# Forgetting attention with a second product of scores that has the keys on the partitions, and row sums turned over as columns

**Profiler page.** One profiled execution on the slowest core, in us unless ns is written; L12 is line 12 of the kernel. 1 busy time (PEld: TensorE's weight loads), 2 busy tenths in 40 slices (PEclk: granted clock), 3 DMA queues, 4 the chain that ended last, 5 costly groups with the idle time before them and its releaser, 6 DMA issues. The chain is left out here.

```text
span 2928.1 us, 47656 instructions
## 1 busy us (share of the span) xinstructions
PE 2769.6 (95%) x19305; PEld 2634.5 (90%) x19305; DVE 1329.0 (45%) x2421; ACT 983.8 (34%) x1994; POOL 133.8 (5%) x107
## 2 busy tenths in 40 slices
PE   6999888899999999999999997889999999999997
PEld 5999767798999999999989996777989999999997
DVE  3236766616433333333461477665183333333335
ACT  4215755625222112211242266555251122111222
POOL 0000011102000000000010001111100000000000
PEclk8999999999999999999999999999999999999999
DMA  8200032132111111111323002221221111111121
GB/s 303 73 33 32 30 117 77 58 132 89 58 58 43 57 58 57 57 58 58 114 70 102 19 16 88 88 75 59 108 74 53 51 50 43 43 43 43 43 88 60
DMA packets 139500, 203.25 MB, mean 69 GB/s; under 512 B 8416, under 2 KB 94480, under 8 KB 138832
## 3 DMA queue, kind: packets, MB, share of 16 engines
q1 hardware_dynamic: 139360, 201.27, 20.1%
HBM read 170.45 MB, written 31.00 MB: 69 GB/s over the span
## 5 line engine op out<-in xcount | busy, mean ns | idle before, releaser
L1685 PE MATMUL ps<-hh,wh 128*128 128x352 f32 x2112 | 692.8, 328 | 15.1 <-DVE wl L1173 11.0
L1687 PE MATMUL ps<-hh,wl 128*128 128x352 f32 x2112 | 681.8, 323 | 0.0
L1686 PE MATMUL ps<-hl,wh 128*128 128x352 f32 x2112 | 680.2, 322 | 0.0
L1685 PE MATMUL ps<-uh,wh 128*128 128x352 f32 x1536 | 500.2, 326 | 4.1 <-DVE modn L1637 2.6
L1687 PE MATMUL ps<-uh,wl 128*128 128x352 f32 x1536 | 493.1, 321 | 0.0
L1686 PE MATMUL ps<-ul,wh 128*128 128x352 f32 x1536 | 493.1, 321 | 0.0
L1685 PEld LDWEIGHTS ps<-hh,wh 128*128 128x128 f32 x2112 | 398.5, 189 | 21.3 <-DVE wl L1173 11.0
L1686 PEld LDWEIGHTS ps<-hl,wh 128*128 128x128 f32 x2112 | 399.9, 189 | 1.3
L1687 PEld LDWEIGHTS ps<-hh,wl 128*128 128x128 f32 x2112 | 398.7, 189 | 0.0
L645 ACT ACTIVATE wh<-raw 128x2048 fp32r<-128x2048 f32 (+1 forms) x86 | 164.4, 1911 | 580.1 <-PE ps L2106 579.2
L1650 DVE TENSOR_TENSOR y<-ps,y 128x352 f32<-128x352 f32 x336 | 172.9, 522 | 351.9 <-PE ps L1687 351.6
(11 more groups left out here) (288 smaller groups left out, 4012.5 us busy)
## 6 DMA issues: line engine op xcount, KB each, us to landing
ada_v<-w_ada SPq DMA_DIRECT2D x32, 1024.0 KB, 6.3
raw<-w_up SPq DMA_DIRECT2D x32, 1024.0 KB, 5.3
raw<-w_down SPq DMA_DIRECT2D x32, 1024.0 KB, 5.0
raw<-w_in SPq DMA_DIRECT2D x12, 1024.0 KB, 7.0
x_kept<-xr SPq DMA_DIRECT2D x6, 1408.0 KB, 9.4
xf<-x_kept SPq DMA_DIRECT2D x2, 4224.0 KB, 13.2
x_kept<-xf SPq DMA_DIRECT2D x6, 1408.0 KB, 5.7
xr<-x_kept SPq DMA_DIRECT2D x2, 4224.0 KB, 13.6
```

Of the source, the lines that this page charges most:

```text
L1685: pe.matmul(out, w_hi, m_hi, start=start and k == 0, stop=False)
L1686: pe.matmul(out, w_hi, m_lo, start=False, stop=False)
L1687: return pe.matmul(out, w_lo, m_hi, start=False, stop=stop and k == nk - 1)
```

**Old kernel.**

| | before |
|---|---|
| median of 3 runs | 2927.61 us |
| profiled execution, its own time | 2929.84 us |
| span of its trace | 2928.1 us |
| TensorE matmul busy | 2769.6 us (95%) |
| VectorE busy | 1329.0 us (45%) |
| ScalarE busy | 983.8 us (34%) |
| GpSimd busy | 133.8 us (5%) |
| mean granted clock of TensorE | 0.983 |

**Task.**

```python
def fox_prompt(q, k, v, logf):
    F = jnp.cumsum(logf, axis=1)
    def block(args):          # 128 queries at a time
        qi, Fi, i = args
        s = jnp.einsum('bqhd,bkhd->bhqk', qi, k).astype(jnp.float32) * SCALE
        s = s + Fi[..., None] - Fk[:, :, None, :]
        s = jnp.where(kpos[None, :] <= qpos[:, None], s, -jnp.inf)
        p = jax.nn.softmax(s, axis=-1)
        return jnp.einsum('bhqk,bkhd->bqhd', p.astype(v.dtype), v)
...
    xp = xp + gt1 * rms_norm(jnp.dot(o, w_out[l]), g_post_mix[l])
```

**Modification.** The exponentials for the product with the values now come from a second product of scores, with the keys on the partitions (`key_scores`), so nothing is transposed. The first product of scores (`row_scores`) stays, one head ahead, only for the row maxima; their negatives are spread into one row of PSUM and copied into a row of the stacked operand `q2`, whose partner row in `k2` holds ones. The exponential goes to SBUF, where the high and low parts are made; five of twelve low parts of a head are made on GpSimd, in a ring of four buffers. The columns 64:128 of the value tile hold ones, so row sums come out of the product with the values. The raw output is copied to SBUF, a product with a unit column makes the sums a column, they are inverted there and spread back. Stacks of operands rotate through three sets; half of a stack is filled by DMA. The first block of output weights is loaded a head earlier, and the first output product waits for the last head only at its last slice.

```diff
+LO_POOL = (1, 3, 5, 8, 10)
+LO_DVE = tuple(p for p in range(12) if p not in LO_POOL)
+LAG = 4
+RING = 4
...
+        def c_piece(p):
+            J, kb = (1, p) if p < 8 else (0, p - 8)
+            q0 = max(512 * J, kb * P)
+            return J, kb, q0, 512 * J + 512 - q0
...
 # SyncE
+                def load_set(n):
+                    j, t, h, r, other = parts(n)
+                    sp.wait_ge(sm("fq_own"), l * 16 + 2 * n + 2)
...
+                    sp.dma_start(q2[j][0:64, :].bitcast(F32), q1[j][r, :].bitcast(F32)).then_inc(done, 16)
+                    sp.dma_start(k1[j][other, :].bitcast(F32), k1[j][r, :].bitcast(F32)).then_inc(done, 16)
...
 # GpSimd
+                stack_rows(2)
+                for n in range(NH_F):
+                    if n < 6:
...
+                        own_q(n + 2)
+                    pt_lo(n, 1)
+                    if n < 6:
...
+                        own_k(n + 2)
+                    pt_lo(n, 3)
+                    if n < 6:
...
+                        k_stack_lo(n + 2)
+                    pt_lo(n, 5)
+                    if n >= 2 and n % 2 == 0:
+                        o_lo(n // 2 - 1, 1)
+                    pt_lo(n, 8)
+                    if n >= 2 and n % 2 == 0:
+                        o_lo(n // 2 - 1, 0)
+                    pt_lo(n, 10)
 # ScalarE
+                def max_row(n, J):
+                    act.wait_ge(sm("fsp_mm"), (l * NH_F + n) * 2 + 2 - J)
+                    copy(q2[n % 3][96:97, 512 * J:512 * J + 512], ps[0:1, 5, :]).then_inc(sm("fm_row"), 1)
+                def fox_exp(n, p):
+                    g = n * HP + p
+                    N = c_piece(p)[3]
+                    act.wait_ge(sm("fc_mm"), l * FL + g + 1)
+                    if g >= RING:
+                        name, v = lows(l, g - RING)
+                        act.wait_ge(sm(name), v)
...
+                    act.activation(pt[g % RING][:, 0:N], ps[:, 2 + g % 2, 0:N], ACT.Exp).then_inc(sm("fs_exp"), 1)
+                def fox_hi(n, p):
...
+                        act.wait_ge(sm("pv_mm"), l * FL + g - RING + 1)
+                    copy(pth[g % RING][:, 0:N], pt[g % RING][:, 0:N]).then_inc(sm("ft_hi"), 1)
 # VectorE (pt_lo on GpSimd is the same for the pieces of LO_POOL)
+                def pt_lo_(n, p):
+                    dve.wait_ge(sm("ft_hi"), l * FL + g + 1)
+                    dve.tensor_tensor(ptl[g % RING][:, 0:N], pt[g % RING][:, 0:N], pth[g % RING][:, 0:N].bitcast(F32),
+                                      ALU.subtract).then_inc(sm("ft_lo"), 1)
 # TensorE
-                def p_transposes(t, e, first):
...
-                            ins = pe.transpose(ps[:, 4 + g % 2, (kb - k0) * P:(kb - k0 + 1) * P], pbuf[e % 2][:, kb * P:(kb + 1) * P], ident[:, :])
+                def key_scores(n, p):
+                    j, g = n % 3, n * HP + p
+                    J, kb, q0, N = c_piece(p)
...
+                        pe.wait_ge(sm("fs_exp"), l * FL + g - 1)
+                    kc = slice(kb * P, (kb + 1) * P)
+                    bank = 2 + g % 2
+                    diag = q0 == kb * P
+                    pe.matmul(ps[:, bank, 0:N], k1[j][:, kc], q1[j][:, q0:q0 + N], start=True, stop=False)
+                    ins = pe.matmul(ps[:, bank, 0:N], k2[j][:, kc], q2[j][:, q0:q0 + N], start=False, stop=not diag)
+                    if diag:
+                        ins = pe.matmul(ps[:, bank, 0:P], causb, identb, start=False, stop=True)
+                def sum_columns(n, J):
...
+                        ins = pe.matmul(ps[:, 4, x:x + 1], raw_out(n, J)[:, x * P:(x + 1) * P], ident[:, 64 - 64 * h:65 - 64 * h],
+                def sum_spread(n, J):
...
+                        ins = pe.matmul(ps[64 * h:64 * h + 64, 4, x * P:(x + 1) * P], rinv[:, i % 2, x:x + 1].broadcast_to([P, 64]), ident[:, :],
+                for n in range(NH_F + 1):
+                    for p in range(HP if n < NH_F else 8):
+                        if n < NH_F:
+                            for a_ in a_at(n, p):
+                                row_scores(n + 1, a_)
+                            key_scores(n, p)
+                            if p == 1:
+                                spread(n, 0)
...
+                        if p >= LAG and n < NH_F:
+                            products(n, p - LAG)
+                        elif n and p < LAG:
+                            products(n - 1, HP + p - LAG)
+                        if n and p in (1, 5):
+                            sum_columns(n - 1, 1 - p // 5)
+                        if n and p in (2, 7):
+                            sum_spread(n - 1, 1 - p // 7)
...
 # output projection
                         for k in range(KT):
+                            if r == 0 and q == 0 and k == KT - 1:
+                                pe.wait_ge(sm("fo_lo"), (l + 1) * 7)
+                                pe.wait_ge(sm("fv_lo"), (l + 1) * 9)
```

More of the change, by code:

```diff
@@ L131, in build @@
         fvl = at("fvl", [P, TT, 192], F32R, o + 14336)
[L132 to L135, removed]
+        k2 = [at("k2a", [P, SEQ], F32R, o + 4096), at("k2b", [P, SEQ], F32R, o + 20480), at("k2c", [P, SEQ], F32R, o + 42624)]
+        q2b = at("q2b", [P, SEQ], F32R, o)
+        pt = [at(f"pt{i}", [P, 512], F32, sz + i * 2048) for i in range(RING)]
         by_layer = []
@@ L264, in build @@
         sm("qraw_in")
+        for i in range(3):
+            sm(f"fset_in{i}")
         PJ = [("f", b, j, c) for c in range(NCH) for b in range(2) for j in range(2)] + \
@@ L339, in w_size, with a_piece, maxes, a_at @@
             return KT * 264 if n == N_FM + U_GATE else KT * 256
-        NBT = [1 if FOX_ORDER[e % 8] < 4 else 2 for e in range(16)]
-        BT = [sum(NBT[:e]) + (e >= R0_AT) for e in range(17)]
-        NFT = BT[16] + 1
+        HP = 12
+        FL = NH_F * HP
+        def a_piece(a):
+            i = 7 - a // 2 if a < 8 else 11 - a
+            w = (i + 1) * 64 if a < 8 else (i + 1) * P
+            return i, (a % 2 if a < 8 else 0), w, a >= 8 or a % 2 == 1
+        def c_piece(p):
+            J, kb = (1, p) if p < 8 else (0, p - 8)
+            q0 = max(512 * J, kb * P)
+            return J, kb, q0, 512 * J + 512 - q0
+        def maxes(n, a):
+            return 13 * n + a + 1 + (a >= 8)
+        def a_at(n, p):
+            if n == 7:
+                return []
+            if n == 0:
+                return [2 * p - 12, 2 * p - 11] if p >= 6 else []
+            return [p]
+        def lows(l, g):
+            n, p = g // HP, g % HP
+            own = LO_POOL if p in LO_POOL else LO_DVE
+            return "ft_lp" if p in LO_POOL else "ft_lo", (l * NH_F + n) * len(own) + own.index(p) + 1
+        def parts(n):
+            return n % 3, n // 2, n % 2, slice(64 * (n % 2), 64 * (n % 2) + 64), slice(64 - 64 * (n % 2), 128 - 64 * (n % 2))
+        def raw_out(n, J):
+            cs = slice(512 * J, 512 * J + 512)
+            return kf[:, max(n // 2, 1), cs] if n % 2 else qf[:, n // 2, cs]
+        def set_uses(n):
+            return len(range(n % 3, NH_F, 3)), n // 3 + 1
         block = ctx.enter_context(nc.Block())
@@ L451, in _ @@
                 load_adas(0)
-                wait_apart(sp, ("const_in", 80), ("f_kept", (l + 1) * 16), ("fz_ok", 5 * l + 2))
-                load_rows(0, 0)
+                sp.wait_ge(sm("f_kept"), (l + 1) * 16)
+                sp.wait_ge(sm("fz_ok"), 7 * l + 2)
+                load_set(0)
                 sp.wait_ge(sm("ada_mm"), NB1 + l * NB2 + 1)
                 load_adas(1)
+                sp.wait_ge(sm("fz_ok"), 7 * l + 5)
+                load_set(1)
                 sp.wait_ge(sm("ada_mm"), NB1 + l * NB2 + 2)
                 load_adas(2)
[L458 to L477, removed]
+                sp.wait_ge(sm("fz_ok"), 7 * (l + 1))
+                for n in range(6):
+                    load_set(n + 2)
+                    if n < 5:
+                        sp.wait_ge(sm("ada_mm"), NB1 + l * NB2 + n + 3)
+                        load_adas(n + 3)
+                sp.wait_ge(sm("fc_mm"), l * FL + 6 * HP)
+                sp.wait_ge(sm("fo_lo"), l * 7 + 4)
                 cs = (a["cache_fox_k"], a["cache_fox_v"])
@@ L556, in _ @@
             pool.memset(epst[:, :], EPS).then_inc(sm("zero_ok"), 1)
-            for l in range(DEPTH):
[L558 to L577, removed]
+            pool.memset(ccol[:, :], 0.0).then_inc(sm("zero_ok"), 1)
@@ new lines, in _, with stack_rows, own_q, own_k @@
+            pool.wait_ge(sm("zero_ok"), 4)
+            pool.memset(ccol[64:68, 0:1], 1.0)
+            pool.memset(ccol[96:97, 0:1], 1.0)
+            pool.memset(ccol[64:68, 1:2], -1.0).then_inc(sm("zero_ok"), 1)
+            for l in range(DEPTH):
+                sk1, sk2, sq1, svh, svl, spth, sptl, wqh, wql, q2, q1, k1, pth, ptl = by_layer[l]
+                def stack_rows(j):
+                    for c, stack in enumerate((k2[j], q2[j])):
```

(295 more changed lines are left out.)

369 lines of the change are left out of this document (118 added, 251 removed).

**After the run.** New time over old: 1.0127, so slower.

The changed kernel takes 2965.95 us (median of 4 runs, 2964.09 to 2967.05) against 2928.22 us; the ratio is 1.0127, with a 95% interval of 1.011 to 1.0143. It is slower by about 38 us.

The account below looks back on a forecast made before the run. TensorE was to set the pace with some stalls at about 23.5 us a head: 48 us won over 16 heads, less about 6 us a layer of filling, plus 2.59 us a layer hidden, about 42 less; 2885 us, between 2835 and 2930.

Parts of the forecast that it names:

- 42 us less: Whole kernel: 48 us won in 16 heads, about 6 us a layer lost filling, 2.59 us a layer hidden at the end.
- TensorE's work in a head rises from about 18 to 21 us: Forgetting attention: second scores with masks about 5 us, transposes gone 4.0, small products about 2 more; about 3 us added.
- about 2 us more: TensorE, each head: one group of eight spread products (1.05 us) becomes two, with eight column products beside them.
- the chain's prices: Instruction times from the old kernel's chain of waits, used to put TensorE's work at roughly 18 us a head before.
- a head takes 26.5 us in the kernel before: Forgetting attention of the old kernel: one pair of heads takes 53.0 us, so a head 26.5 us.
- the old stage is paced by hand-offs, and the new order frees it: Forgetting attention: no engine full, a three-engine chain with two buffers sets the pace; transposes idle 21.3 us; one PSUM trip replaces two.
- 23.5 us a head: New forgetting attention: TensorE sets the pace with some stalls; 3 us less a head, times 16 heads, 48 us.
- filling the new pipeline costs 6 us a layer: Start of each forgetting attention: filling, with GpSimd's three stacks ahead of its first low part, costs about 6 us.
- 2.6 us at the end of each layer are hidden: End of each layer: 2.59 us of waiting for the last low output part is hidden.
- the way to a slower kernel is GpSimd at 2.59 us a low part: Rival: GpSimd's low parts delay ScalarE and TensorE through the ring; head 27.5 us, kernel 2955 us; slower given 0.14.

**Why the forecast of 42 us less was wrong.**

**The main cause.** The changed kernel goes at the pace of TensorE's own work, and that work grew by more than was forecast, most of all through the small fp32 products for row maxima and row sums. In a head of 26.0 us TensorE is busy for 26.0 us. The small products cost 5.66 us of it (spread of maxima 2.04, sums as columns 1.58, spread of inverses 2.04), where the kernel before paid 1.05 us a head for its one group of spreads. With three quarters of these products left out, and the second scores and everything else kept, the kernel took 2913.92 us: 52 us less than the changed kernel and 0.5% less than the kernel before. With three quarters left out of the spread of inverses alone it took 2948.04 us, and a head shortened from 26.1 to 24.8 us, by as much as TensorE's rows did. So TensorE's work sets the time, and the small products are the part of it that turned a gain into a loss. They do not alone make TensorE full: without three quarters of them it is still busy 162.5 of 165 us.

Between the 42 us less that were forecast and the 38 more that came lie 80 us. About 60 of them are in the period of a head, by the second layer's rows: 26.1 us and not 23.5 after, 25.4 and not 26.5 before, times 16. The other 20 lie at the starts and ends of the layers.

**Step: TensorE's work in a head rises from about 18 to 21 us.** This is where it failed. The direction was right; the price of the small products and the work before were put too low. The second scores cost 5.30 us a head against 4.0 us for the transposes that went, near the forecast. The small products were put at "about 2 us more" and were 4.6 us more: 5.66 less 1.05. The forecast took the old price of a group of eight, 1.05 us, from rows in which the products went by turns into two halves of the partitions; the new ones go into one half and take 2.04 us for eight. When the spread of the maxima alone was turned over to two halves, its row fell from 1.02 to 0.59 us and the whole kernel to 2957.88 us. The column products took 1.58 us where about 1 was left for them. Last, the base: with the chain's prices (36 transposes at 0.11 us, 60 products at 1.42 us for twelve, spreads 1.05, 0.2 for clearing, and row scores 5.49 and modulation 2.06 as in the changed kernel) the head before is about 19.9 us, an estimate, and not 18. From 19.9 to 26.0 is about 6 us more, where 3 were forecast. How far the base was off is not settled: TensorE's busy time before, 161.5 us in a stretch of 185, would be 22 us a head, but it counts overlaps and a clock of 0.95.

The Trainium skill, page "TensorEngine Tiling (Array Packing)", section "Tiling Modes", says that an array of 128x64 tiles holds two that can run in parallel. The trace agrees in direction: four such products took 1.02 us in one half and 0.59 us in two.

**Step: a head takes 26.5 us in the kernel before.** That came from a stretch of 53 us laid over one pair of heads, the longest. The rows in which the products of the four pairs start, from the chain of waits of the kernel before, lie 50.8 us apart on the mean, 25.4 a head:

```profile
1834.89 2.46 PE ps L2002 x12
1884.68 2.29 PE ps L2002 x12
1937.54 2.36 PE ps L2002 x12
1987.41 2.56 PE ps L2002 x12
```

So the steady part had less to win than was thought, and the new 26.1 us is a loss of about 0.7 us a head.

**Step: the old stage is paced by hand-offs, and the new order frees it.** This was right as a mechanism. TensorE's idle time in the second layer's stage fell from 23.5 to 3.1 us, and its granted clock there rose from 0.95 to 0.99. But the freed time was spent: TensorE's busy time in the stage rose from 161.5 to 191.9 us. The forecast of 23.5 us a head added stalls to a work of 21 us; there were next to no stalls, and the work was 26.

**Step: filling the new pipeline costs 6 us a layer.** Near. From the sliding attention's first exponential to the first product with the values the second layer takes 145.1 us against 136.9, and the first layer 145.5 against 136.3. With the first head's maxima narrowed to 128 keys this was 143.1 and 142.0 us, hardly clear of the differences between traces, and the whole time did not move measurably (2963.01). Nor did it when a load for which TensorE waited 3.1 us in the second layer was moved ahead in its queue (2965.05): another wait took its place. What makes up the rest of these 8 to 9 us is open; it holds moved work as well as waiting.

**Step: 2.6 us at the end of each layer are hidden.** They were not won. From the last product with the values to the first mean behind the output projection the second layer takes 96.3 us before (2019.1 to 2115.4) and 97.6 after (2052.1 to 2149.7). The wait itself is gone: behind the last product TensorE waited 1.6 us for GpSimd's low part before, and for none after. But the row sums of the last half head now have to be turned over and spread behind the last product, and the chain of waits has these steps, 3.1 us, in its place (copy of the raw output, columns, inverse, spread):

```profile
2052.73 0.61 ACT kf L739
2053.38 1.07 PE ps L2080 x8
2054.47 0.19 DVE rinv L1581
2054.71 1.17 PE ps L2089 x8
```

The early load of the output weights has a price as well: shortly before the last product VectorE's split of these weights (L1263) stands in the chain of waits for 2.75 us, ahead of a low part:

```profile
2046.98 1.05 DVE ptl L1567
2048.03 2.75 DVE wl L1263
2050.78 0.20 DVE ptl L1567
```

**Step: the way to a slower kernel is GpSimd at 2.59 us a low part.** The time went to that side, 2966 against its 2955, but not by that way. GpSimd's 512-column low parts took 1.29 us on the mean. With all low parts on VectorE and none on GpSimd the kernel took 2964.62 us, the same.

**What to carry to other kernels.**

Before an idle engine is given more work, add up its bill for one round from rows that the new instructions will match, the small ones too: eight small products cost 2.04 us here, as much as nine score passes over 512 columns at 0.23 us. An order that removes all waits gains only what the work leaves; here TensorE's wait of 23.5 us a layer was traded for 30.4 us of its work. And take a period from the starts of several rounds, not from one stretch.

**What the runs showed of the hardware that was not expected.**

A product with one moving column is not nearly free. Four of the column products, eight records, take 0.79 us in the chain of waits, 0.099 us a record, not far below the 0.128 of a record with 128 moving columns and 64 columns of weights. With the other three left out, one such product, two records, took 0.12 us.

The Trainium skill, page "TensorE: Matmul & The Clock Gate", section "LDWEIGHTS (loading the stationary operand)", gives columns divided by 1.2 as the nanoseconds of a weight load; for 128 columns that is an estimate of 107 ns. The measured 99 ns is near it, so the load of the 128 columns of weights may be the price; no run shows it, and the trace's own records of these loads last 188 to 192 ns and overlap.

The product behind a group of fp32 ones can also pay: in the chain of waits of one head, the first score pass over 512 columns behind a spread of inverses took 0.43 us, the second pass of the same scores right behind it 0.23 us. Not every group does this: behind the two spreads of maxima of that head, three products with the values took 0.72 and 0.73 us, where 0.75 is usual. The reason was not tested.
